# Refilling every expert weight buffer in two halves instead of one transfer

**Profiler page.** One profiled execution on the slowest core, in us unless ns is written; L12 is line 12 of the kernel. 1 busy time (PEld: TensorE's weight loads), 2 busy tenths in 40 slices (PEclk: granted clock), 3 DMA queues, 4 the chain that ended last, 5 costly groups with the idle time before them and its releaser, 6 DMA issues.

```text
span 772.0 us, 10273 instructions
## 1 busy us (share of the span) xinstructions
PE 729.5 (94%) x4195; PEld 426.5 (55%) x4195; DVE 237.3 (31%) x566; ACT 127.6 (17%) x249; POOL 20.0 (3%) x39
## 2 busy tenths in 40 slices
PE   8999999999999999999999999999898789769985
PEld 7859944488888884554345345344343434333452
DVE  3446399653305013562112112112111111110211
ACT  3424011116224010211101011011010001100111
POOL 1112000110000000000000000000000000000000
PEclk9999999999999999999999999999999899999999
DMA  9972244363333682699999999999999999999994
GB/s 310 387 285 74 94 149 177 112 208 125 110 110 109 285 368 110 227 362 430 429 424 425 428 430 427 426 428 427 428 424 430 424 430 426 431 423 430 426 428 187
DMA packets 38240, 246.30 MB, mean 319 GB/s; under 512 B 4483, under 2 KB 6704, under 8 KB 25522
## 3 DMA queue, kind: packets, MB, share of 16 engines
q1 hardware_dynamic: 35794, 245.47, 78.0%
q10 hardware_dynamic: 2400, 0.17, 0.2%
HBM read 244.58 MB, written 1.05 MB: 318 GB/s over the span
## 4 chain that ended last, share of the span: by engine, by line
PE 75%; DMA 24%; DVE 1%; POOL 0%; issue 0%; ACT 0%; SPq 0%; POOLq 0%; DVEq 0%
PE ps L1394 18%; PE ps L1642 15%; DMA ring<-in_w_exp_in_dram 12%; PE ps L1406 9%; DMA ring<-in_w_exp_out_dram 6%; DMA arena<-in_w_exp_in_dram 6%; PE ps L1664 6%; PE ps L1418 5%; PE ps L1704 4%; PE ps L1616 4%; PE ps L1564 4%; PE ps L1681 2%; PE ps L1437 2%; PE ps L1699 1%; PE ps L1352 1%; PE ps L1581 1%
## 5 line engine op out<-in xcount | busy, mean ns | idle before, releaser
L1394 PE MATMUL ps<-xs_hT,ring 128*128 128x256 f32 x640 | 140.8, 380 | 0.2 <-DVE xs_hT L845 0.2
L1394 PEld LDWEIGHTS ps<-xs_hT,ring 128*128 128x128 f32 x640 | 120.9, 190 | 17.4 <-issue 1.6
L1642 PE MATMUL ps<-ring,arena 128*64 128x512 f32 x320 | 76.7, 626 | 4.4 <-DMA ring<-in_w_exp_in_dram 4.4
L1406 PE MATMUL ps<-ring,xs_hT 128*128 128x512 f32 x160 | 69.2, 592 | 0.0
L1642 PE MATMUL ps<-arena 128*64 128x512 f32 x256 | 60.4, 615 | 2.0 <-DVE level_mask L1287 1.1
L1270 DVE TENSOR_TENSOR arena<-arena,ps 128x256 f32<-128x256 f32 x20 | 12.1, 606 | 139.5 <-ACT arena L761 139.5
L1642 PEld LDWEIGHTS ps<-ring,arena 128*64 128x64 f32 x320 | 22.6, 137 | 51.1 <-issue 48.1
L1406 PEld LDWEIGHTS ps<-ring,xs_hT 128*128 128x128 f32 x160 | 30.3, 190 | 36.8 <-issue 36.8
L1616 PE MATMUL ps<-causal,arena 128*128 128x128 f32 x416 | 49.1, 276 | 0.0
L1704 PE MATMUL ps<-level_mask,chunk_keep 128*128 128x512 f32 x104 | 48.1, 605 | 1.0 <-DVE level_mask L1287 1.0
L1616 PEld LDWEIGHTS ps<-causal,arena 128*128 128x128 f32 x416 | 47.5, 192 | 2.3 <-issue 2.3
(11 more groups left out here) (254 smaller groups left out, 610.9 us busy)
## 6 DMA issues: line engine op xcount, KB each, us to landing
ring<-in_w_exp_in_dram SPq DMA_DIRECT2D x34, 2048.0 KB, 38.8
arena<-in_w_exp_in_dram SPq DMA_DIRECT2D x25, 2048.0 KB, 39.6
ring<-in_w_exp_out_dram SPq DMA_DIRECT2D x18, 2048.0 KB, 39.9
ring<-in_w_in_dram SPq DMA_DIRECT2D x14, 2048.0 KB, 9.9
arena<-in_w_exp_out_dram SPq DMA_DIRECT2D x8, 2048.0 KB, 39.6
xs_hT<-in_w_exp_in_dram SPq DMA_DIRECT2D x4, 2048.0 KB, 36.7
xs_hT<-in_w_exp_out_dram SPq DMA_DIRECT2D x3, 2048.0 KB, 47.3
ring<-in_w_out_dram SPq DMA_DIRECT2D x2, 2048.0 KB, 7.7
```

Of the source, the lines that this page charges most:

```text
L1394: last = mm(o[:, c * S2:(c + 1) * S2], w[:, k, c * P:(c + 1) * P], hT[:, k, :], start=k == 0, stop=k == KD - 1)
L1406: last = mm(o[:, a * W:(a + 1) * W], hT[:, k, a * P:(a + 1) * P], w[:, k, :], start=k == 0, stop=k == KD - 1)
L1642: last = mm(ps[f * CAP:(f + 1) * CAP, 6 + n % 2, :].rearrange("p (g q b) -> p g q b", g=2, b=2), xg[:, k, at_slot:at_slot + CAP], high_col ...
```

**Old kernel.**

| | us |
|---|---|
| median of 3 runs (lowest, highest) | 777.3 (777.23, 777.79) |
| profiled execution, its own time | 774.12 |
| its span | 772.0 |

**Task.**

```python
# one layer, float32: x (1, 256, 1024)
h = rms_norm(x, mix_norm_g)
x = x + hybrid_mixer(h, ...)          # attention, HGRN2 recurrence, conv, gates, w_out
h = rms_norm(x, ffn_norm_g)
# mixture of 32 SwiGLU experts: top-1 of 4 groups, then top-2 of its 8 experts per token
y = 0
for e in range(32):
    gate, up = split(t @ w_exp_in[e], 2)                     # w_exp_in[e]:  1024 x 1024
    y = y + combine[:, e:e+1] * ((silu(gate) * up) @ w_exp_out[e])   # w_exp_out[e]: 512 x 1024
x = x + y
```

**Change tried.** Each refill from part 11 to part 94 is issued as two transfers of 1 MB (8 KB per partition). The first goes out once the first half of the place's old part has been used, the second once all of it has. For this TensorE counts up `s_half_used` in the middle of every part, in all four product loops. Both halves count up the same semaphore, and TensorE waits for both before it starts on the part. Part 95 is loaded as before.

```diff
-        HALVED = 2
         s_half_used = sem("first_half_of_part_used")
-        landed_half = [sem(f"first_half{i}_landed") for i in range(HALVED)]
...
-            return landed_third, counted + 16 * (third // SLOTS + 1)
+            return landed_third, counted + 16 + 32 * (third // SLOTS)
...
-                    if third < SLOTS + HALVED:
+                    last = third == E * EXP - 1
+                    if not last:
                         sp.wait_ge(s_half_used, third - SLOTS + 1)
-                        load_half(third, expert[n], 0, landed_half[third - SLOTS])
+                        load_half(third, expert[n], 0, third_sem(third)[0])
                     n_used, part_used = USES[third - SLOTS]
                     sp.wait_ge(s_in_used[part_used] if part_used < 2 else s_out_used, n_used + 1)
-                    if third < SLOTS + HALVED:
+                    if not last:
                         load_half(third, expert[n], 1, third_sem(third)[0])
                     else:
                         load_use(third, expert[n])
...
                 def third_landed(third):
                     landed_third, count = third_sem(third)
-                    pe.wait_ge(landed_third, count)
-                    if SLOTS <= third < SLOTS + HALVED:
-                        pe.wait_ge(landed_half[third - SLOTS], 16)
+                    pe.wait_ge(landed_third, count - 16 if third == E * EXP - 1 else count)
...
# high_in
-                        if third < HALVED and k % CB == CB // 2 - 1:
+                        if k % CB == CB // 2 - 1:
                             last.then_inc(s_half_used, 1)
...
# high_out, and the same in low_out
+                        if f == FT // 2 - 1:
+                            last.then_inc(s_half_used, 1)
...
# low_in
+                        if k % CB == CB // 2 - 1:
+                            last.then_inc(s_half_used, 1)
```

**After the run.** Run time went up by 0.78%.

| | us |
|---|---|
| after: median of 8 runs (lowest, highest) | 780.83 (779.91, 785.76) |
| before, in the same comparisons | 776.37 |
| ratio after to before, 95% interval | 1.0078 [1.0062, 1.0094] |
| profiled execution after, its span | 777.8 (before 772.0) |

A forecast was written before the change was run, and what follows sets the result against it. The prediction took the weight stream to bound the kernel from 346 us on. 777.3 + 5.9 (packets) - 0.1 (early start) = 783.1 us, leaned down to a forecast of 782.5 us, between 776.8 and 789.0.

The forecast's parts named there:

- What bounds the kernel: From 346 us on: the weight stream, with DMA engines busy all the time at 426 to 430 GB/s.
- The gain from the early start: Refill of the third place, near 345 us: at most 0.1 us; refills issued earlier elsewhere only stand longer in a full queue.
- The price of a packet: 82 refills, 8 more data packets per engine each: about 9 ns per extra packet, 5.9 us in all.
- The upper bound of 10.6 us: 82 refills at the 416 GB/s of the one stretch nearly all 8 KB packets, just behind the idle spots: 10.6 us.
- the opposite reading: At 346 to 348 us, 430 GB/s with 8 KB packets: they still reach the full rate, so the kernel ends not slower.
- the rival that the 427 GB/s are a limit which 8 KB packets still reach: Weight stream: limit of memory or all engines together; time stays at 777.2 us; chance of within 0.2% 0.27.
- The second completion: Each of 82 refills: one more completion, listed as added, with no size given.
- The sum of 5.9 - 0.1: Whole kernel: 5.9 us for extra packets less 0.1 us for the early start, giving 783.1 us from 777.3.

**Why the prediction was right.**

**The main cause.** Each data packet of the weight stream costs its DMA engine about 9.5 ns beyond its bytes, and halving the packets from 16 KB to 8 KB adds 8 of them to each of 82 refills in a stretch where the DMA engines set the pace. The stream ran at 427 GB/s before and at 421 after, with the DMA engines busy all the time in both. A 2 MB part takes an engine 4.918 us with 16 KB packets and 4.995 us after the change. 82 x 0.077 us = 6.3 us; the last weights landed 5.8 us later and the profiled span grew by 5.8 us, from 772.0 to 777.8. With the kernel before and only the packets made 8 KB (one transfer and one completion a part and the old waits; rows of the weights lie in other places, so the output is wrong) the time was 782.34 us against 775.79, ratio 1.0081 [1.0052, 1.011]; the change itself has 1.0078 [1.0062, 1.0094]. The Trainium skill, "DMA: Bandwidth & Descriptors", section "Why small descriptors are slow (HBM only)", says that a packet carries a fixed overhead whatever its size; this trace agrees that there is one. The section makes it about 3 cycles, with 32 bytes moved in a cycle, and 32 bytes of description for each operation. A 16 KB packet takes 615 ns here (4.918 us for 8), 1.2 ns for 32 bytes, so by that section it would be an estimate of 3.6 to 4.8 ns. The size doesn't agree: the runs show 9.5 ns for packets of 8 KB, about twice that, and they decide. No run separates how much of it arises in the DMA engine and how much in the memory behind it.

**What bounds the kernel: right.** The prediction said that the weight stream sets the end from 346 us on, with no idle DMA time behind it. The DMA share is 1.01 over 350 to 730 us before and after (the slices of the page before run from 423 to 431 GB/s, a little wider than the 426 to 430 it named), and TensorE's busy time hardly moved (729.5 to 730.9 us).

**The gain from the early start: right, and so was its reason, but for one word.** The prediction said that a refill issued earlier only stands longer in a full queue, and gave at most 0.1 us for the one small gap it could fill. That gap, at 344 to 346 us, went from 397 to 434 GB/s, worth 0.2 us at most. With both halves held back until the whole place was used, the kernel took 781.44 us, ratio 1.0078, as with the early start.

The refills did go out earlier. Here is what the sync engine waited for from 350 to 530 us (us in total, times, longest us), before:

```profile
SPq L472 <- PE ps L1642: 69.1, 19, 7.1
SPq L472 <- PE ps L1664: 43.2, 10, 7.0
SPq L472 <- PE ps L1681: 24.8, 10, 5.2
SPq L472 <- PE ps L1699: 13.1, 4, 5.1
```

and after:

```profile
SPq L496 <- PE ps L1639: 24.4, 19, 5.3
SPq L496 <- PE ps L1661: 21.0, 12, 5.3
SPq L496 <- PE ps L1680: 7.8, 7, 4.4
SPq L496 <- PE ps L1700: 4.0, 4, 2.8
```

Before, it stood 150.2 of these 180 us waiting for TensorE to be done with a place, and each issue in 400 to 500 us took 0.33 us. So in this stretch the wait that the change shortens was the last one before an issue, and it fell to 57.2 us. It bought nothing, because the transfers already stood 25.2 us between issue and landing (median, 400 to 500 us), five times the 4.9 us in which 2 MB drain: the DMA engines never ran out of work. The queue was not yet full, as the prediction had it from 346 us on; that it was never empty is enough.

Later the queue itself holds the sync engine. From 530 to 720 us it waited only 31.1 us for TensorE before, and not at all after. Its issues near 640 us (start us, us from the start of the first to the end of the last, how many), before:

```profile
643.66 19.70 SPq L472 DMA_DIRECT2D ring<-in_w_exp_in_dram  x4
```

and after:

```profile
640.05 2.55 SPq L496 DMA_DIRECT2D arena<-in_w_exp_in_dram  x1
642.78 5.63 SPq L496 DMA_DIRECT2D xs_hT<-in_w_exp_out_dram  x2
648.59 4.17 SPq L496 DMA_DIRECT2D arena<-in_w_exp_out_dram  x2
653.53 8.92 SPq L496 DMA_DIRECT2D arena<-in_w_exp_in_dram  x4
```

Of the 19.70 us before, the four issues of 2 MB themselves take 2.3 to 5.8 us each, 14.6 us in all, and 4.1 us are waits for TensorE. After the change an issue of 1 MB takes 2.0 us in the median (640 to 700 us), where a free one takes 0.33 us. That is why the chain of waits after the change is full of issues of the sync engine: 32% of the span stands there on the line of the half loads. That it is the full queue behind them that holds the engine is read from these lengths; no run changed the queue.

**The price of a packet: right, by a sum from two rates.** 2 KB packets at 387 GB/s against 16 KB packets at 427 gave 9 ns a packet and 5.9 us in all. Measured between 16 and 8 KB it is 9.5 ns, between 16 and 4 KB 9.2 ns. With 4 KB packets the kernel took 793.74 us, 18.0 us above before, where 24 more packets for each of 82 refills at 9.1 ns give 17.9.

**The upper bound of 10.6 us: not needed.** It took the 416 GB/s of 344 to 350 us in the kernel before as the rate of 8 KB packets. Over 380 us they run at 421. The stretch of 6 us still had idle spots in it, as the prediction suspected. It also couldn't carry the opposite reading: the 430 GB/s of 346 to 348 us, which the prediction gave as the ground for ending not slower (8 KB packets still reach the full rate), is a swing inside 2 us, and no long stretch shows it. So the rival that the 427 GB/s are a limit which 8 KB packets still reach fell: in the long stretch they reached 421, and 4 KB packets 409.

**The second completion: named as added, and given no price; that held.** Between the change and the kernel that moves 8 KB packets in one transfer with one completion, the small packets (16 for each completion) are 1282 against 643 in 200 us, and the bytes moved 83.97 against 83.98 MB. The Trainium skill, "DMA: Bandwidth & Descriptors", section "Anatomy of one DMA — SWDGE (gpsimd) path", calls the write to the semaphore essentially free on this chip; these runs, on the sync engine's queue, agree.

**The time.** The forecast of 782.5 us from 777.3 is a loss of 5.2 us; measured are 4.5 us between the medians (776.37 and 780.83), and 0.78% with an interval of 0.62 to 0.94%, which is 4.8 to 7.3 us. The sum of 5.9 - 0.1 lies inside it. The prediction leaned a little below its sum; nothing in the runs asks for that.

**What to carry to other kernels.**

Look first whether the DMA engines ever run out of work. Where their share stands at 1.0 and a transfer stands in the queue for several times the time in which it drains (25 to 49 us against 4.9 us for 2 MB here), an earlier issue buys nothing, and all that counts is bytes and packets. This holds even where the sync engine visibly waits for a place before each issue, as it did here for 150 of 180 us: such a wait can cost only by letting the queue run empty, and here it never did. There, cut a transfer only in a way that keeps its contiguous runs long, and only for the few transfers that fall in front of an idle spot; each extra packet on an engine cost about 9.5 ns here, which a transfer of 2 MB feels as 1.5% at 8 KB and 4.5% at 4 KB. Two rates of the same trace with two packet sizes are enough to price this ahead.

**What the runs showed of the hardware.**

Cutting a part by partitions (0 to 63, then 64 to 127), with 16 KB packets and two completions, halved the stream: 217 GB/s at a DMA share of 1.01, and 1156.13 us in place of 775.79. The busy share doesn't tell such a stretch from a healthy one, only the bytes do. The Trainium skill, "SBUF — State Buffer", section "Door 1: The DMA port swizzle (why `[64,N]` ≈ `[32,N]`)", says that partitions 0 to 63 lie behind only 8 of 16 ports, with an asymptote of about 218 GB/s, and the rate of 217 agrees. The Trainium skill, "SBUF — State Buffer", section "Can I just issue two DMAs to hit both halves?", says that two transfers aren't joined to reach all ports; the two halves stood one behind the other in the queue here, and the rate agrees with that too.

The time from issue to landing of a weight transfer also fell, from 46.59 us for the last one before to 28.34 us after, though the stream was slower. Less data stood in the queue, while the sync engine was held in its issues as before. Between 500 and 700 us the medians are about 49 us for 2 MB in 16 KB packets, 33 us for 2 MB in 8 KB packets, 26 us for 1 MB in 8 KB packets and 24 us for 2 MB in 4 KB packets, so both more packets and more transfers go with less data in the queue. How the depth of the queue is counted was not tried.
